# A two-block network on one core: the pooled sums' copy, the query product, the first period and the last norm in another order

## The diff under test

It has four parts.

- In `c_vec`, the pooled sums' copy stands ahead of softplus and the gated product in its chunk.
- In the pipeline, VectorE's part 5 (L2069, L2071) moves from half 4 to half 5, where it comes behind the masked copies and the state's step.
- In the first period, the fills of the step matrices are parted: level 1 ahead of the pipeline, level 2 in half 3, levels 3 and then 4 to 5 in half 5. `split_early` moves to half 3 on both engines. ScalarE's part 4 for group 1 moves from half 3 to half 4, behind the turning's copies there.
- In the last norm, VectorE multiplies x by the gain in the weight stream (panels 0 to 2) or beside the shift's preparation (panel 3). The rest, `gain * (-mean * scale) + shift` by row and column, is an outer product of two rows, made by TensorE into PSUM from high and low parts of both (a contraction over 66 partitions of which six are used), and one VectorE pass for each 128 x 512 block multiplies by the scale and adds it. ScalarE's eight passes and VectorE's eight wide ones go. POOL clears the 66-partition tile, loads the gain to all partitions and six single rows.

```diff
 def panel_middles(...):
             op = vec.bn_stats(small[:, 24 * t + 6 * p:24 * t + 6 * p + 6], X[:, t, cols])
+            if name == "odd" and p < 3:
+                op.then_inc(sem("out_measured"), 1)
 c_vec, each(c):
+            g, odd = divmod(c - POOL_AT, 2)
+            if c > POOL_AT and odd:
+                pooled(g)
             for step, first in ((softplus, STICK_AT + 1), (gated_head, STICK_AT + 5)):
                 if head_at(c, first) is not None:
                     step(head_at(c, first))
-            if c > POOL_AT:
-                g, odd = divmod(c - POOL_AT, 2)
-                if odd:
-                    pooled(g)
-                else:
-                    scaled(g - 1)
+            if c > POOL_AT and not odd:
+                scaled(g - 1)
 level_vec:
-                if n == 0 and t == 0 and k <= 2:
+                if n == 0 and t == 0 and k <= 4:
                     vec.wait_ge(sem("steps_filled"), k)
-    VEC_AHEAD, VEC_BEHIND = {3: [3]}, {1: [1], 2: [2], 4: [4, 5], 10: [8]}
+    VEC_AHEAD, VEC_BEHIND = {3: [3]}, {1: [1], 2: [2], 4: [4], 5: [5], 10: [8]}
 pipeline(..., begin):
                     level(eng, n, (half + 1) // 2, "TY"[half % 2])
+                if n == 0:
+                    begin(eng, half)
 d_pool, at its end:
-        rows_back(LD, 1, "d_norm_loaded")
+        gp.dma_start(LD[:, :], a["ln_g_2"][1].partition_broadcast(128)).then_inc(sem("d_norm_ready"), 16)
+        gp.memset(GB[:, :], 0.0).then_inc(sem("state_cleared"), 1)
+        gp.memset(NR[:, :, :], 0.0).then_inc(sem("state_cleared"), 1)
+        gp.wait_ge(sem("state_cleared"), 3)
+        gp.memset(NR[:, :, 1::32], 1.0).then_inc(sem("state_cleared"), 1)
+        for row in (0, 32, 64):
+            for i, nm in enumerate(("ln_g_2", "ln_b_2")):
+                gp.dma_start(GB[row + i:row + i + 1, :], a[nm][1].partition_broadcast(1)
+                             ).then_inc(sem("d_pair_loaded"), 16)
 d_pe, at its end:
+        pe.wait_ge(sem("norm_shift_made"), 1)
+        for t in range(2):
+            tr = pe.transpose(PS[4][0:66, 128 * t:128 * t + 128], NR[:, t, :], ident[:, :])
+        tr.then_inc(sem("offset_made"), 1)
+        pe.wait_ge(sem("pair_high_made"), 2)
+        pe.wait_ge(sem("pair_low_made"), 2)
+        for i in range(8):
+            cols = slice(PANEL * (i // 2), PANEL * (i // 2) + PANEL)
+            if i == 7:
+                pe.wait_ge(sem("out_added"), 1)
+            pe.matmul(PS[OUT_BANKS[i]][:, :], ZP[:, 128 * (i % 2):128 * (i % 2) + 128], GBP[:, cols],
+                      start=True, stop=True).then_inc(sem("offset_made"), 1)
 d_act:
-        for rows in (slice(0, 2), slice(2, 10)):
-            act.activation(STEPS_I[:, rows, :, :]..., ident_b..., ACT.Copy).then_inc(sem("steps_filled"), 1)
-            if rows.start == 0:
+        def begin(act, half):
+            if half == 3:
+                fill_steps(2, 2)
                 split_early(act, True)
+            if half == 5:
+                fill_steps(3, 3)
+                fill_steps(4, 5)
+        fill_steps(1, 1)
+        def prep(act, n, part):
+            if n == 1 and part == 4:
+                return
+            if n == 1 and part == 5:
+                prep_act(act, n, 4)
+            prep_act(act, n, part)
-        split_units(act, True, jo, 4, 28)
+        split_units(act, True, jo, 4, 12)
+        act.wait_ge(sem("d_pair_loaded"), 96)
+        act.activation(GBP[:, :], GB[:, :], ACT.Copy).then_inc(sem("pair_high_made"), 1)
+        split_units(act, True, jo, 16, 16)
         norm_act(act, 1)
-        ...eight activations of X with scale and bias
+        act.wait_ge(sem("offset_made"), 1)
+        act.activation(ZP[:, :], PS[4][0:66, 0:S], ACT.Copy).then_inc(sem("pair_high_made"), 1)
 d_vec:
-        split_early(vec, False)
+        def begin(vec, half):
+            if half == 3:
+                split_early(vec, False)
+        def out_gain(p):
+            cols = slice(PANEL * p, PANEL * p + PANEL)
+            if p < 3:
+                vec.wait_ge(sem("out_measured"), 2 * p + 2)
+            vec.tensor_tensor(X[:, :, cols], X[:, :, cols], LD[:, cols]..., ALU.mult).then_inc(sem("out_gained"), 1)
         for p in range(4):
             ...
+            if p == 1:
+                vec.wait_ge(sem("pair_high_made"), 1)
+                vec.tensor_tensor(GBP[32:34, :], GB[32:34, :], GBP[32:34, :].bitcast(F32), ALU.subtract
+                                  ).then_inc(sem("pair_low_made"), 1)
             panel_middles(vec, jo, p, "odd", 1)
+            if p == 0:
+                vec.wait_ge(sem("d_norm_ready"), 16)
+                vec.wait_ge(sem("state_cleared"), 4)
+            if p < 3:
+                out_gain(p)
         norm_scales(vec, 1)
-        ...the shift, and for each panel a product with the gain and a sum with the shift
+        vec.scalar_tensor_tensor(out=NR[:, :, 0::32], scalar=-1.0, in0=small[:, 48:52:2]...,
+                                 in1=small[:, 52:54]..., op0=ALU.mult, op1=ALU.mult).then_inc(sem("norm_shift_made"), 1)
+        out_gain(3)
+        vec.wait_ge(sem("pair_high_made"), 2)
+        vec.tensor_tensor(ZP[64:66, :], PS[4][64:66, 0:S], ZP[64:66, :].bitcast(F32), ALU.subtract
+                          ).then_inc(sem("pair_low_made"), 1)
+        for i in range(8):
+            ...
+            vec.wait_ge(sem("offset_made"), i + 2)
+            op = vec.scalar_tensor_tensor(out=X[:, i % 2, cols], in0=X[:, i % 2, cols],
+                                          scalar=small[:, 52 + i % 2:53 + i % 2], in1=PS[OUT_BANKS[i]][:, :],
+                                          op0=ALU.mult, op1=ALU.add).then_inc(sem("out_added"), 1)
 SP:
-                sp.wait_ge(sem("odd_normed"), n + 1)
+                sp.wait_ge(sem("out_added"), 2 * n + 2)
```

More of the change, by code:

```diff
@@ L1813, in build @@
     LE = at("d_even_rows", [128, 2, D], F32, PH + 96)
-    LD = at("d_norm_rows", [128, 2, D], F32, PH + 80)
+    LD = at("d_norm_gain", [128, D], F32, PH + 80)
+    GB = at("d_norm_pair", [66, D], F32, PH + 50)
+    GBP = at("d_norm_pair_parts", [66, D], F32R, PH + 66)
+    NR = at("d_shift_pair", [128, 2, 66], F32, PH + 24)
+    ZP = at("d_shift_parts", [66, S], F32R, PH + 26)
+    OUT_BANKS = (0, 1, 2, 3, 5, 6, 7, 0)
     x_kept2 = dram("x_kept2", [S, D])
@@ L2343, in build, with pipeline @@
     ACT_AHEAD, ACT_BEHIND = {1: [1], 2: [2]}, {3: [3, 4], 4: [5], 6: [6], 7: [7]}
-    VEC_AHEAD, VEC_BEHIND = {3: [3]}, {1: [1], 2: [2], 4: [4, 5], 10: [8]}
+    VEC_AHEAD, VEC_BEHIND = {3: [3]}, {1: [1], 2: [2], 4: [4], 5: [5], 10: [8]}
     POOL_AHEAD, POOL_BEHIND = {}, {4: [4], 5: [5]}
-    def pipeline(eng, level, state, prep, post, score, first, last, ahead, behind):
+    def pipeline(eng, level, state, prep, post, score, first, last, ahead, behind, begin):
         for n in range(GROUPS + 1):
@@ L2515, in last @@
                 gp.dma_start(X[:, :, :], XKEPT2).then_inc(sem("x_back2"), 16)
-        pipeline(gp, idle, idle, prep_pool, post_pool, idle, idle, last, POOL_AHEAD, POOL_BEHIND)
+        pipeline(gp, idle, idle, prep_pool, post_pool, idle, idle, last, POOL_AHEAD, POOL_BEHIND, idle)
         gp.wait_ge(sem("turned"), TD_o.first + 8)
-        rows_back(LD, 1, "d_norm_loaded")
+        gp.dma_start(LD[:, :], a["ln_g_2"][1].partition_broadcast(128)).then_inc(sem("d_norm_ready"), 16)
[7 more added lines that the diff above has]
+                             ).then_inc(sem("d_pair_loaded"), 16)
     def d_pe(pe):
@@ L2555, in d_pe @@
         prep_pe(pe, 1, 1)
-        pipeline(pe, level_pe, state_pe, prep_pe, idle, score_pe, idle, last, PE_AHEAD, PE_BEHIND)
+        pipeline(pe, level_pe, state_pe, prep_pe, idle, score_pe, idle, last, PE_AHEAD, PE_BEHIND, idle)
         await_step(pe, "state_act", "o0", GROUPS - 1)
         run_pe(pe, plan["odd_out"], turned_ready(pe, TD_o), None, lambda c: o_turn(pe, 7) if c == 2 else None)
+        pe.wait_ge(sem("norm_shift_made"), 1)
[10 more added lines that the diff above has]
+                      start=True, stop=True).then_inc(sem("offset_made"), 1)
     def d_act(act):
@@ L2625, in last @@
                 split_units(act, True, jo, half - 6, 1)
-        pipeline(act, level_act, state_act, prep_act, post_act, idle, idle, last, ACT_AHEAD, ACT_BEHIND)
+        pipeline(act, level_act, state_act, prep, post_act, idle, idle, last, ACT_AHEAD, ACT_BEHIND, begin)
         split_units(act, True, jo, 3, 1)
         o_high(act, 7)
-        split_units(act, True, jo, 4, 28)
+        split_units(act, True, jo, 4, 12)
+        act.wait_ge(sem("d_pair_loaded"), 96)
+        act.activation(GBP[:, :], GB[:, :], ACT.Copy).then_inc(sem("pair_high_made"), 1)
+        split_units(act, True, jo, 16, 16)
         norm_act(act, 1)
-        act.wait_ge(sem("norm_shift_made"), 1)
-        for n in range(4):
-            cols = slice(PANEL * n, PANEL * n + PANEL)
-            for t in range(2):
```

(5 more changed lines are left out.)

26 lines of the change are left out of this document (12 added, 14 removed).

## The computation

```python
def second_block(x, ...):
    for layer in range(2):
        y = even_layer(...) if layer % 2 == 0 else odd_layer(...)
        x = layer_norm(ALPHA * x + y, ln_g[layer], ln_b[layer])

def layer_norm(x, g, b):           # over the last axis
    return (x - mean) * rsqrt(var + 1e-5) * g + b

def multiscale_pool(u, w_pool, pool_scale):   # even layer: 4 groups of 256 columns
    pooled = windowed mean of u over 2, 4, 8 or 16 tokens, less u
    return (pooled @ w_pool[group]) * pool_scale

def odd_layer(x, ...):             # 32 heads of 64; r, w, k, v, kk, a from x
    for t: state = state * w_t + (state @ -kk_t) (kk_t * a_t)^T + v_t k_t^T
           o_t = state @ r_t
    return (norm(o) + bonus) * silu(g) @ w_o
```

## Where the time went without the edit

| | us |
|---|---|
| median of 3 runs | 2569.45 (2566.88 to 2571.76) |
| the profiled execution | 2569.91 |
| its span, first to last instruction | 2568.0 |
| TensorE busy | 2464.5, 96% |
| VectorE busy | 1495.9, 58% |
| ScalarE busy | 1253.7, 49% |
| mean granted TensorE clock | 0.986 of full speed |

### Its profile

One profiled execution on the slowest core, in us unless ns is written; L12 is line 12 of the kernel. 1 busy time (PEld: TensorE's weight loads), 2 busy tenths in 40 slices (PEclk: granted clock), 3 DMA queues, 4 the chain that ended last, 5 costly groups with the idle time before them and its releaser, 6 DMA issues.

```text
span 2568.0 us, 38999 instructions
## 1 busy us (share of the span) xinstructions
PE 2464.5 (96%) x15976; PEld 2053.5 (80%) x15976; DVE 1495.9 (58%) x1964; ACT 1253.7 (49%) x1656; POOL 179.3 (7%) x208
## 2 busy tenths in 40 slices
PE   8999999999999999999999999989899999988897
PEld 6886888878788888887887888878788888788775
DVE  5457445585566566665444544445667555688666
ACT  5446444574555555554444444434445445555443
POOL 2002000000000000000000100000000001144320
PEclk9999999999999999999999999999999999999998
DMA  7756666655545555556555555525556677323252
GB/s 248 240 177 140 203 206 208 200 180 186 200 172 185 190 196 180 183 182 239 192 189 193 190 194 170 172 103 182 175 200 218 216 227 248 106 53 85 93 198 99
DMA packets 238313, 463.41 MB, mean 180 GB/s; under 512 B 9952, under 2 KB 31657, under 8 KB 236384
## 3 DMA queue, kind: packets, MB, share of 16 engines
q1 hardware_dynamic: 219392, 422.08, 49.3%
q0 software_dynamic: 18464, 39.22, 5.6%
q10 hardware_dynamic: 320, 0.13, 0.0%
HBM read 446.66 MB, written 14.74 MB: 180 GB/s over the span
## 4 chain that ended last, share of the span: by engine, by line
PE 45%; DVE 5%; ACT 2%; issue 1%; DMA 1%; SPq 0%; ACTq 0%; DVEq 0%
PE bank L331 12%; PE bank L333 12%; PE bank L332 12%; PE bank L2129 2%; DMA raw<-in_od_w_g 1%; DVE d_products L2099 1%; PE bank L357 1%; PE bank L358 1%; PE bank L359 1%; PE bank L1970 1%; PE bank L2531 1%; PE bank L2226 1%; PE bank L2199 0%; PE bank L1599 0%; DVE d_steps L2148 0%
## 5 line engine op out<-in xcount | busy, mean ns | idle before, releaser
L268 DVE TENSOR_TENSOR w_low<-raw,w_high 128x1024 fp32r<-128x1024 f32 x768 | 929.6, 1222 | 815.3 <-ACT w_high L262 814.5
L262 ACT ACTIVATE w_high<-raw 128x1024 fp32r<-128x1024 f32 x768 | 805.0, 1057 | 932.9 <-PE bank L333 900.8
L331 PE MATMUL bank<-w_high,b_h_high 128*128 128x512 f32 x704 | 277.2, 394 | 1.5 <-DVE b_h_low L511 1.5
L333 PE MATMUL bank<-w_high,b_h_low 128*128 128x512 f32 x704 | 275.1, 391 | 0.0
L332 PE MATMUL bank<-w_low,b_h_high 128*128 128x512 f32 x704 | 274.9, 390 | 0.0
L331 PE MATMUL bank<-w_high,a_h_high 128*128 128x512 f32 (+1 forms) x640 | 247.8, 387 | 2.3 <-DVE w_low L268 2.3
L333 PE MATMUL bank<-w_high,a_h_low 128*128 128x512 f32 (+1 forms) x640 | 246.7, 385 | 0.0
L332 PE MATMUL bank<-w_low,a_h_high 128*128 128x512 f32 (+1 forms) x640 | 246.5, 385 | 0.0
L331 PE MATMUL bank<-w_high,c_x_high 128*128 128x512 f32 x512 | 203.3, 397 | 0.7 <-DVE c_x_low L505 0.7
L332 PE MATMUL bank<-w_low,c_x_high 128*128 128x512 f32 x512 | 200.2, 391 | 0.0
L333 PE MATMUL bank<-w_high,c_x_low 128*128 128x512 f32 x512 | 200.1, 391 | 0.0
(11 more groups left out here) (372 smaller groups left out, 3713.6 us busy)
## 6 DMA issues: line engine op xcount, KB each, us to landing
raw<-in_w_up SPq DMA_DIRECT2D x88, 1024.0 KB, 4.8
raw<-in_w_in SPq DMA_DIRECT2D x76, 1024.0 KB, 5.1
raw<-in_ev_w_in SPq DMA_DIRECT2D x48, 1024.0 KB, 5.1
raw<-in_w_down SPq DMA_DIRECT2D x44, 1024.0 KB, 5.0
raw<-in_w_out SPq DMA_DIRECT2D x16, 1024.0 KB, 5.1
raw<-in_ev_w_out SPq DMA_DIRECT2D x16, 1024.0 KB, 5.0
raw<-in_od_w_r SPq DMA_DIRECT2D x16, 1024.0 KB, 5.1
raw<-in_od_w_k SPq DMA_DIRECT2D x16, 1024.0 KB, 5.0
```

Of the source, the lines that this page charges most:

```text
L262: act.activation(wh[n % 4][:, :, 0:width], raw_half, ACT.Copy).then_inc(sem("w_high_made"), 1)
L268: vec.tensor_tensor(wl[n % 4][:, :, 0:width], raw_half, wh[n % 4][:, :, 0:width].bitcast(F32), ALU.subtract).then_inc(sem("w_low_made"), 1)
L331: pe.matmul(b, xh, wh[n][:, k % 2, 0:width], start=(c == 0 and k == 0), stop=False)
L333: mm = pe.matmul(b, xl, wh[n][:, k % 2, 0:width], start=False, stop=(c == j.chunks - 1 and k == 3))
```

## On the chip

Change in run time: -0.51%.

| | before | after |
|---|---|---|
| median us (5 runs each) | 2570.3 (2566.88 to 2572.38) | 2555.59 (2555.24 to 2559.22) |
| ratio to before | | 0.9949, 95% interval 0.9939 to 0.9960 |
| profiled execution, us | 2569.91, span 2568.0 | 2555.39, span 2553.4 |

The forecast was 2555.2, in a range of 2551 to 2561. The interval of the ratio is 10.3 to 15.7 us off the time before; the sum of the parts was 14.3. Whether the parts came out as they were worked out is another question, and the stages answer it. They are cut at first products of TensorE (L1553, L1599, L2129 before, L1555, L1601, L2135 after) and at the end of the last product L333; the other lengths are differences of start times in the timelines.

The account below looks back on a forecast made before the run. TensorE, busy for 96% of the span, was taken as the bound, with VectorE setting the tail. Pooled sums 7.2 + query product 0.7 + first period 3.0 + last norm 3.4 = 14.3; 2569.45 - 14.3 = 2555.2 us, range 2551 to 2561.

Parts of the forecast that it names:

- Pooled sums, 7.2: Copy first in four groups: 2 x (1.55 idle + 1.7 clock) + 2 x 0.34 us, clock staying up after 0.5 idle.
- Query product, 0.7: Periods 0 to 6, query product behind the masked copies: 0.7 us gained in all, bounds -1 and +2.5.
- In one period of eight: Odd layer: VectorE's L2423 took 1.115 us instead of 0.17 in one period, while a 1.27 us POOL product ran.
- Rival 3: Odd layer: POOL's later products hold VectorE in every period, 0.95 in up to five more, 4.75: 2559.9 us; chance 0.11.
- set by something else just begins sooner, and there I count no gain: Odd periods: where an "issue" gap, the longest 3.0 us, outlasts the masked-copy wait, no gain was counted.
- First period, 3.0: Reordered first odd period: third turning starts at 2224.2 instead of 2227.21; 3.0 us gained, bounds 1.5 and 5.
- copies that wait for a fill: Period 0, a sign of being right: its longest TensorE gap now ends by copies waiting for a step-matrix fill.
- 2.9 remains: First period, behind the third turning: transposes wait for the query product until about 2225.9 instead of 2228.8, keeping 2.9 us.
- The loads moved by 4 us: First period: SP's group loads, freed about 4 us later by the moved split, cost nothing; first reader over 10 us on.
- Last norm, 3.4: Tail gains 3.6 us, POOL's clearing beside the weight stream's splits costs 0.2; 3.4 in sum, bounds 2.2 and 4.2.
- the prediction's signs of being wrong: L2423 held in several periods; TensorE waiting for a panel 2 split; TensorE-set tail steps; "issue" gaps growing by the gain.
- The cover of 0.2 us: Last matrix's weight stream: next split ends at 2514.1, TensorE needs it at 2514.3; if short, just the shortage is lost.

Follow-up runs that it names:

- the repeat: The changed kernel run once more without any edit, to see how far one program differs from itself: 2556.29 us.
- pooled alone: The kernel before with only the pooled sums' copy put ahead of softplus and the gated product: 2563.24 us, ratio 0.9973.
- norm alone: The kernel before with only the last norm changed: 2565.14 us, ratio 0.9983.
- the longer waits: The changed kernel with extra VectorE copies ahead of the pooled sums' copy in each group, lengthening TensorE's idle time: 2559.6 us, a single run.
- the loads spread: The changed kernel with SyncE's loads of values, norm rows and gate put behind the next group's other loads and half 6's turning: 2548.67 us, ratio 0.9911.
- the removal of the hold: The changed kernel with GpSimd's bonus sum product and its product for the group after next moved away from VectorE's small passes: 2555.66 us, ratio 0.9945.
- what it covered and the finer stores: The changed kernel with the loads spread, GpSimd's products moved away and a store behind each of the last eight VectorE passes: 2542.4 us, ratio 0.9891.
- the kernel with the earlier fill: The changed kernel with the third step-matrix fill ahead of ScalarE's part 5 in half 4 instead of at half 5: 2559.41 us, ratio 0.9960.

## Looking back

### Why the prediction was right, step by step

The time was right, and the sum of 14.3 stands beside 14.0 when each part is read from traces with the same code: 7.2 for the sums; 2.2 for period 0 (28.12, 28.40, 27.91 and 29.13 with the new order, mean 28.4, against 30.6); 1.7 for periods 1 to 6 (176.4, the mean of the four traces named under the repeat, against 178.1, that of before, pooled alone and norm alone); 2.9 for the norm, 3.1 in the tail less 0.2 in the weight stream. The 1.7 isn't clear of the scatter, as the traces behind the two means overlap. By the ratios of the parts run alone the four are worth 6.9, -0.5, 1.5 and 4.4 us, in sum 12.3, each uncertain by about 3. That the sum came so near is partly luck, as three terms were off in opposite directions: the query product by +1.0, the first period by -0.8, the norm by -0.5. In the two profiled executions alone chance plays too: the untouched front takes 2.4 us more after, and in before's trace periods 1 to 6 were the longest of the three with that code.

- **Pooled sums, 7.2.** Right in all its steps: idle 0.45 for 0.5, clock 1.00, 7.2 us. The choice that 0.5 is short enough rested on one row, 0.78; the longer waits show that it had room, as the clock still stayed up after 1.63.
- **Query product, 0.7.** The net was near enough, the two steps behind it were not. "In one period of eight" was read as GpSimd's timing, to be made worse by 0.8 us of delay. But the pass is held with the query product in its old place too: over 0.4 us in four, two and two periods of the other traces with that place and the loads as before, and in five with the loads spread (median 0.949 us above). With the new place it is five, three, three, two, two and three while GpSimd's products and the loads stay. So one trace made it look rarer than it is, and that the new place brings the hold isn't shown. What does show is the cover: behind an issue gap of 2.1 us or more in the same period, 14 times in the traces with GpSimd's products in place, the pass took 0.17 each time. Rival 3's mechanism is there, with its price, but not its time: the removal of the hold gained nothing while the gaps were there. The Trainium skill ("SBUF — State Buffer", Who interferes with whom) lets tensor_scalar take the port pair shared with GpSimd and wait for the whole of the other's instruction; the ends at 2313.24 and 2313.26 agree.
- **Issue gaps.** The step "set by something else just begins sooner, and there I count no gain" held, and was the costliest one not looked into: what the profile couldn't explain, up to 3.0 us a time, was worth 7 us by itself and 13 with what it covered and the finer stores, nearly as much as the whole change.
- **First period, 3.0.** Up to the third turning 3.4 came for 3.0 against the first trace (4.4 against the two others with the old order), through the third fill behind the sums' exponentials, as worked out (its end 12.6 us into the period for 13.1). But TensorE's idle time in this stretch fell by 0.4 only: its products on the old path, which ran at the lower clock, got shorter, and the longest gap is not ended by copies that wait for a fill (2.08), as the prediction had it, but by VectorE's transposes behind its part 4 (2.70). The step that failed is "2.9 remains". Behind the turning 1.6 us went again: halves 6 and 7 took 0.8 more, and half 9 0.74, most of it a new issue gap of 0.53 (1.47 in the kernel with the earlier fill). The loads moved by 4 us were costed at nothing because their first reader is far; they were in the way of something else than their readers, the instructions. With the loads spread, half 9 is 2.74 us again, as in the four traces with the old order; in the others with the new order it is 2.96 to 4.72.
- **Last norm, 3.4.** The tail gave 3.1 for 3.6: the eight passes take 5.36 us where 7 x 0.60 + 0.69 = 4.89 was worked out from L1167 (the nearest form, but not the same price), and begin 0.2 later; the stores then take 0.3 more, not 0.5. The weight stream cost the 0.2 set down for it, but not by the clearing. In panel 2 TensorE's weight load waits for VectorE's split behind the pair's remainder and the gain pass, one of the prediction's signs of being wrong, like the hold in several periods (timeline of VectorE and of TensorE's weight loads):

```profile
2495.30 2.28 DVE L2785 TENSOR_TENSOR d_norm_pair_parts<-d_norm_pair,d_norm_pair_parts 2x2048 fp32r<-2x2048 f32 x1
...
2500.13 1.23 DVE L2767 TENSOR_TENSOR X<-X,d_norm_gain 128x1024 f32<-128x1024 f32 x1
2501.27 1.22 DVE L268 TENSOR_TENSOR w_low<-raw,w_high 128x1024 fp32r<-128x1024 f32 x1
2502.54 0.19 PEld L331 LDWEIGHTS bank<-w_high,d_o_high 128*128 128x128 f32 x1 [0.37 <-DVE w_low L268]
```

From its first product to its last the matrix takes 88.50 to 88.55 us in the ten traces with the new norm and 88.27 to 88.29 in the four with the old one. The cover of 0.2 us wasn't in the rows: by the prediction's own terms, with 2.45 for the remainder, the split ends at 2506.97 + 2.45 + 2.5 + 1.22 + 1.23 = 2514.4, behind the 2514.3 at which it is wanted. The clearing, which no row had shown, took 1.83 us and cost nothing: the one wait for a split beside it, of 0.13 us, is in all 14 traces (timeline of GpSimd):

```profile
2467.80 1.83 POOL L2527 MEMSET d_norm_pair<- 66x2048 f32 x1
```

### What to carry to other kernels

Gaps put down to "issue" amid dense small products are worth a look at the DMA view: if an instruction packet lands just before each gap ends, try moving bulk loads away from that stretch. An edit that gains nothing may be hidden behind such a gap, so try it again once the gap is gone, and look at a rare slow instruction in several traces before calling it rare. A step that is moved takes its loads along, and these cost more than their readers show.

### What the hardware showed

- Instructions come by DMA during the run, in packets of 16 KB, and TensorE stood for up to 3.4 us until one had landed. With SyncE's loads at 262 to 286 GB/s in half 5 it was late, at about 80 it was not; in half 6 of period 4 it was late by 1.22 us at 69 GB/s. Whether the packet waits in the DMA engines or is asked for late isn't settled. The Trainium skill ("Runtime: NRT & Kernel Launch", Instruction fetch mechanics) tells of refills in 16 KiB blocks and calls their cost mostly hidden; the packets agree, the cost here doesn't.
- A VectorE pass of 0.17 us on 8 columns takes up to 1.16 while GpSimd runs a product of 1.28, and one of 0.69 us takes 1.49.
- The granted clock stayed at its upper level after waits of 0.90, 1.17 and 1.63 us, and went to the lower one after 1.90 and 2.06.
